# Expert blocks of 64 and 128 rows in turn, ordered by token count, and an activation of two VectorE operations

**Trace summary.** The page is one execution under the profiler, slowest core; times in us unless marked ns, Lnnn a source line. Parts: engine busy times, 40 slices in busy tenths (PEclk is TensorE's granted clock), DMA queues, the critical chain, the costliest instruction groups (busy, mean ns, idle before and its releaser), DMA issues.

```text
span 1562.1 us, 22575 instructions
## 1 busy us (share of the span) xinstructions
PE 1506.6 (96%) x8449; PEld 1179.3 (75%) x8449; DVE 1380.6 (88%) x1074; ACT 1006.1 (64%) x820; POOL 225.0 (14%) x236
## 2 busy tenths in 40 slices
PE   4999999998899999999999999999999999999996
PEld 2674468756688888888888888888888888888873
DVE  6888577487999999999999999999999999999997
ACT  4332433344577777777777777777777777777772
POOL 3343031000011111111111111111111111110061
PEclk9999999997999999999999999999999999999998
DMA  9788020216799999999999999999999999999992
GB/s 362 266 303 333 25 96 30 73 68 239 261 378 404 382 388 386 380 384 400 384 387 389 390 387 388 381 384 383 398 393 394 382 383 393 380 379 395 375 377 110
DMA packets 89144, 507.16 MB, mean 325 GB/s; under 512 B 11248, under 2 KB 12576, under 8 KB 37760
## 3 DMA queue, kind: packets, MB, share of 16 engines
q1 hardware_dynamic: 74256, 454.11, 74.3%
q0 software_dynamic: 9104, 34.08, 6.2%
q10 hardware_dynamic: 5728, 18.18, 2.9%
HBM read 477.51 MB, written 28.84 MB: 324 GB/s over the span
## 4 chain that ended last, share of the span: by engine, by line
PE 91%; DVE 5%; DMA 1%; ACT 1%; issue 1%; POOL 0%; SPq 0%; DVEq 0%; POOLq 0%; ACTq 0%
PE ps L2326 67%; PE ps L2342 2%; PE ps L1366 2%; PE ps L2305 2%; PE ps L1438 2%; PE ps L1352 2%; PE ps L1358 2%; PE ps L1355 2%; PE ps L1265 1%; DMA Wt<-in_ada_w 1%; PE ps L1360 1%; PE ps L2383 1%; PE ps L2315 1%; PE ps L2232 1%; PE ps L2249 1%
## 5 line engine op out<-in xcount | busy, mean ns | idle before, releaser
L1622 DVE TENSOR_TENSOR w_lo<-w_raw,w_hi 128x2048 fp32r<-128x2048 f32 x384 | 865.3, 2289 | 63.0 <-ACT w_hi L1616 59.2
L1616 ACT ACTIVATE w_hi<-w_raw 128x2048 fp32r<-128x2048 f32 x384 | 736.3, 1919 | 273.4 <-PE ps L2326 273.4
L2326 PE MATMUL ps<-w_hi,xTh 128*128 128x512 f32 x1024 | 406.2, 397 | 4.1 <-DVE xTl L2062 2.2
L2326 PE MATMUL ps<-w_lo,xTh 128*128 128x512 f32 x1024 | 400.0, 391 | 0.0
L2326 PE MATMUL ps<-w_hi,xTl 128*128 128x512 f32 x1024 | 275.0, 391 | 0.0
L2326 PEld LDWEIGHTS ps<-w_hi,xTh 128*128 128x128 f32 x1024 | 192.9, 188 | 51.2 <-issue 7.5
L2326 PEld LDWEIGHTS ps<-w_hi,xTl 128*128 128x128 f32 x1024 | 192.9, 188 | 40.5
L2326 PEld LDWEIGHTS ps<-w_lo,xTh 128*128 128x128 f32 x1024 | 192.8, 188 | 38.0
L2326 PE MATMUL ps<-w_hi,aTh 128*128 128x512 f32 x512 | 202.6, 396 | 0.0
L2326 PE MATMUL ps<-w_lo,aTh 128*128 128x512 f32 x512 | 199.5, 390 | 0.0
L1664 POOL TENSOR_TENSOR carried<-iotaE 128x1 f32<-128x1 f32 x64 | 27.9, 436 | 992.6 <-PE ps L2305 870.1
(11 more groups left out here) (425 smaller groups left out, 1590.6 us busy)
## 6 DMA issues: line engine op xcount, KB each, us to landing
w_raw<-in_moe_w_gu SPq DMA_DIRECT2D x256, 1024.0 KB, 6.6
w_raw<-in_moe_w_down SPq DMA_DIRECT2D x128, 1024.0 KB, 7.4
y_rows<-R ACTq DMA_DIRECT2D x30, 512.0 KB, 7.6
Wt<-in_ada_w SPq DMA_DIRECT2D x10, 1024.0 KB, 4.8
y_rows<-Wt POOLq DMA_DIRECT2D x1, 8704.0 KB, 24.6
Wt<-in_ada_w SPq DMA_DIRECT2D x16, 512.0 KB, 11.7
Wt<-in_w_in SPq DMA_DIRECT2D x4, 2048.0 KB, 9.7
R<-in_ada_w SPq DMA_DIRECT2D x6, 1024.0 KB, 8.3
```

The source lines that it names most:

```text
L1616: nc.scalar.activation(w_hi[:, at[-1] % HI_SLOTS, :], w_raw[:, at[-1] % RAW_SLOTS, :], ACT.Copy).then_inc(hi_rdy, 1)
L1622: nc.vector.tensor_tensor(w_lo[:, s, :], w_raw[:, s, :], w_hi[:, at[-1] % HI_SLOTS, :].bitcast(F32), ALU.subtract).then_inc(lo_rdy, 1)
L2326: ins = mm(ps[:, bank0 + c, :], x[:, k, :], w[:, 512 * (banks * i + c):512 * (banks * i + c) + 512], start=(first and i == 0 and x is xh a ...
```

**Starting point.**

| | before |
|---|---|
| median of 3 runs | 1565.62 us (1563.85 to 1565.75) |
| span of the profiled execution | 1562.1 us |
| PE busy | 1506.6 us (96%) |
| DVE busy | 1380.6 us (88%) |
| ACT busy | 1006.1 us (64%) |
| share of PE in the chain that ended last | 91%, of it line 2326 (the experts' matmuls) 67% |
| experts' stage, 440 to 1500 us | PE busy 1060.00, DVE 994.66, ACT 803.76 us, DMA share 0.98 |

**Task.**

```python
top_v, top_i = lax.top_k(logits, TOP_K)          # 512 tokens, TOP_K = 4, N_EXPERTS = 32
gates = jax.nn.softmax(top_v, axis=-1)
...
def expert_block(args):                          # x_blk: rows of one expert, 1024 wide
    x_blk, e = args
    gu = x_blk @ w_gu[e] + b_gu[e]               # w_gu[e]: 1024 x 2048
    gate = jnp.minimum(gu[:, :D_FF], SWIGLU_LIMIT)          # 7.0
    up = jnp.clip(gu[:, D_FF:], -SWIGLU_LIMIT, SWIGLU_LIMIT)
    act = (up + 1.0) * (gate * jax.nn.sigmoid(SWIGLU_ALPHA * gate))   # 1.702
    return act @ w_down[e] + b_down[e]           # w_down[e]: 1024 x 1024
```

**Patch.** Steps 2 to 29 take their experts in an order found on the chip. The 28 experts are ranked by their number of tokens. The 14 with the fewest take the even steps, with blocks of 64 rows; the other 14 take the odd steps, with blocks of 128 rows. An expert of the first kind with more than 64 tokens gets further blocks of 128 rows in the loop behind the last expert. The number of the expert is read from a table in each step.

A 64-row block has its high part in columns 0 to 63 of xTh and its low part in 64 to 127. One matmul multiplies both by the same weights, once with w_hi and once with w_lo. The result has high and low sums in two halves of the partitions; ScalarE moves a half across, VectorE adds. The second product of a 64-row block has as many matmuls as before.

In all steps the activation uses Silu, x * sigmoid(x), in place of Sigmoid, and two VectorE operations in place of three; the factor 1/1.702 is applied when the activation is copied out of its transpose. Further rows of y_rows are zeroed early in the kernel.

```diff
-MAXOV = 15
+MAXOV = 17
+SLO, SHI = 2, E - 2
+SMALLS = (SHI - SLO) // 2
+SB = BLK // 2
...
+            pool.dma_start(y_d[SLO * BLK:SHI * BLK, :].rearrange("(b w p) d -> w p b d", w=2, p=SB)[1],
+                           zero_src[0:SB].unsqueeze(1).to_broadcast([SB, SHI - SLO, D])).then_inc(y_zero, 16)
...
             with sp.Fori(1, E // 2) as m:
+                ids = [expert_at(sp, 2 * m + i) for i in (-1, 0, 1)]
                 for s in range(2):
                     for c in range(CHUNKS):
-                        load(sp, 2 * m + s if c < KT else 2 * m + (s - 1), c, lap(m, s, c))
+                        load(sp, ids[s + 1] if c < KT else ids[s], c, lap(m, s, c))
...
+            def move_parts(gu_end):
+
+                wait_used(act, gu_end)
+                mv = halves_of(sig_b)
+                s_.activation(mv[0:SB], ps[SB:P, 0:4:2, :], ACT.Copy).then_inc(moved, 1)
+                s_.activation(mv[SB:P], ps[0:SB, 1:4:2, :], ACT.Copy).then_inc(moved, 1)
+
+            def silu_small(i):
+                act.wait_ge(sum_rdy, i)
+                s_.activation(sig_b[:, 0:512], act_b[:, 0:512], ACT.Silu, scale=ALPHA).then_inc(sig_rdy, 1)
...
+                was_small = smalls is not None
+                if was_small:
+                    move_parts(before(KT - 1))
+                    xt_evac(n, e, small)
+                    silu_small(smalls)
+                else:
+                    silu(n - 1, before(KT - 1))
+                    xt_evac(n, e, small)
...
                 v.scalar_tensor_tensor(out=act_b, in0=sig_b, scalar=sat[:, 0:1], in1=act_b, op0=ALU.min,
-                                       op1=ALU.mult).then_inc(half_rdy, 1)
-                dve.wait_ge(half_rdy, n + 1)
-                v.scalar_tensor_tensor(out=two(act_b), in0=ps[:, 0:2, :], scalar=LIMIT, in1=two(act_b), op0=ALU.min,
                                        op1=ALU.mult).then_inc(act_rdy, 1)
...
+            def sums_small(i, gu_end):
+
+                mv, both_ = halves_of(sig_b), halves_of(act_b)
+                wait_used(dve, gu_end)
+                dve.wait_ge(moved, 2 * i)
+                v.tensor_tensor(both_[0:SB], ps[0:SB, 0:4:2, :], mv[0:SB], ALU.add)
+                v.tensor_tensor(both_[SB:P], ps[SB:P, 1:4:2, :], mv[SB:P], ALU.add).then_inc(sum_rdy, 1)
+
+            def swiglu_small(n, i):
+                gate, up_ = act_b[:, 0:512], act_b[:, 512:1024]
+                dve.wait_ge(sum_rdy, i)
+                v.tensor_scalar(up_, up_, 1.0 - LIMIT, 1.0 + LIMIT, ALU.max, ALU.min).then_inc(up_rdy, 1)
+                dve.wait_ge(sig_rdy, n + 1)
+                dve.wait_ge(up_rdy, n + 1)
+                v.scalar_tensor_tensor(out=gate, in0=sig_b[:, 0:512], scalar=sat[:, 0:1], in1=up_, op0=ALU.min,
+                                       op1=ALU.mult).then_inc(act_rdy, 1)
...
+            order_steps()
+            split_lo(dve, place(0, 0))
+            order_ids()
+            block_counts()
+            x_lo(0)
+            for c in range(1, KT):
                 split_lo(dve, place(0, c))
-                if c == 0:
-                    x_lo(0)
+                if c == 2:
+                    blocks()
...
+            def both_parts(at, k):
+
+                wait_made(pe, lo_rdy, at)
+                for c in range(4):
+                    cols_ = slice(512 * c, 512 * c + 512)
+                    mm(ps[:, c, :], xTh[:, k, :], w_hi[:, at[-1] % HI_SLOTS, cols_], start=False, stop=False)
+                    ins = mm(ps[:, c, :], xTh[:, k, :], w_lo[:, at[-1] % RAW_SLOTS, cols_], start=False, stop=(k == KT - 1))
+                ins.then_inc(w_used, 1)
...
-                bias(n, (half,))
+                bias(n, halves)
```

More of the change, by code:

```diff
@@ L219, in build @@
         row_of = sb("row_of", [P, 2, TT * TOPK], U32)
+        idI = sb("idI", [P, E], I32)
+        key_c = sb("key_c", [P, 1])
+        id_c = sb("id_c", [P, 1], BF16)
+        key = sb("key", [P, 1])
+        place_c = sb("place_c", [P, 3])
+        small_c = sb("small_c", [P, 1], BF16)
         early = ExitStack()
@@ L309, in build @@
         block_oh, block_t = [Rc(lo, lo + TT * TOPK * NB // 2).bitcast(BF16).rearrange("p (m j) -> p m j", j=NB)
-                             for lo in (19456, 19832)]
+                             for lo in (19456, 19848)]
         block_p = block_oh
@@ L316, in build @@
         pick = Rc(19832, 19832 + TT * TOPK * E).rearrange("p (m e) -> p m e", e=E)
+        cmp = Rc(13312, 13312 + MAXOV * E).rearrange("p (j e) -> p j e", e=E)
+        keys = Rc(13888, 13888 + E)
+        below = Rc(13920, 13920 + SHI - SLO)
+        small_r = Rc(13952, 13952 + E)
+        extra_r = Rc(13984, 13984 + E)
+        at_step_oh = Rc(14016, 14016 + HALF).bitcast(BF16)
+        both = Rc(14048, 14048 + TT * TOPK)
         iotaL = Rc(14336, 14336 + BLK)
@@ L674, in _ @@
             g.tensor_scalar(low_row[:, 1:2], low_row[:, 0:1], -2.0, 1.0, ALU.mult, ALU.add).then_inc(cst_pool, 1)
+            link(g.iota(idI[:], pattern=[[1, E]], base=0, channel_multiplier=0))
+            link(g.iota(id_c[:], pattern=[[0, 1]], base=0, channel_multiplier=1, allow_small_or_imprecise_dtypes=True))
+            link(g.iota(key_c[:], pattern=[[0, 1]], base=0, channel_multiplier=1, allow_small_or_imprecise_dtypes=True))
+            for first, mul in ((-SLO, 1), (SHI - 1, -1)):
+                link(g.affine_select(out=key_c[:], in_=key_c[:], compare_op=ALU.is_ge, fill=float(2 * E * S),
+                                     base=first, pattern=[[0, 1]], channel_multiplier=mul))
             for i, job in enumerate(SETS):
@@ L1543, in build @@
         sig_b, act_b = Rc(11264, 12288), Rc(12288, 13312)
+        halves_of = lambda buf: buf.rearrange("p (w c) -> p w c", w=2)
+        is_small = lambda n: SLO <= n < SHI and n % 2 == 0
+        smalls_to = lambda n: (n - SLO) // 2 + 1
+        total_e = ps[:, 7, TT * E:TT * E + E]
+        total_c = ps[0:E, 7, (TT + 1) * E:(TT + 1) * E + 1]
+        small_p = ps[:, 7, (TT + 2) * E:(TT + 3) * E]
+        ids_p = ps[0:1, 7, (TT + 3) * E:(TT + 4) * E]
         ysb = [Rc(15360, 16384), Rc(16384, 17408)]
@@ L1690, in _ @@
             pool.wait_ge(tok_rdy, 2)
-            with pool.Fori(1, E // 2) as m:
+            pool.wait_ge(ids_rdy, 1)
+            with pool.Fori(SLO // 2, SHI // 2) as m:
                 for s in range(2):
-                    gather(2 * m + s, s, 1)
+                    gather(2 * m + s, s, 1, expert_at(pool, 2 * m + s), BLK if s else SB)
+            for n in range(SHI, E):
+                gather(n, n % 2, 1, n)
             def rows(t, which, ks, sem_in):
@@ L1721, in _ @@
                 with pool.Fori(0, ov) as j:
-                    gather(E + j, 0, 0)
+                    gather(E + j, 0, 0, E + j)
                 pool.wait_ge(y_out[0], 16 * (E // 2 - 1) + 16 * ov)
@@ new lines, in xt_evac, with at_evac @@
+            def xt_evac(n, e, small=False):
+                act.wait_ge(xt_mm, n + 1)
+                s_.activation(sel[:], bsel[:, bass.ds(e, HALF + 1)][:, 0:HALF + 1:HALF], ACT.Copy,
+                              scale=0.5 if small else 1.0).then_inc(sel_rdy, 1)
+                (turned_small if small else turned)(n, xt_mm, xTh, xt_ev)
+            def at_evac(n, small=False):
+                (turned_small if small else turned)(n, at_mm, aTh, at_ev, 1.0 / ALPHA)
+            def move_parts(gu_end):
+                wait_used(act, gu_end)
+                mv = halves_of(sig_b)
+                s_.activation(mv[0:SB], ps[SB:P, 0:4:2, :], ACT.Copy).then_inc(moved, 1)
+                s_.activation(mv[SB:P], ps[0:SB, 1:4:2, :], ACT.Copy).then_inc(moved, 1)
@@ L1774, in sigmoid, with silu, y_store @@
+            def silu_small(i):
+                act.wait_ge(sum_rdy, i)
+                s_.activation(sig_b[:, 0:512], act_b[:, 0:512], ACT.Silu, scale=ALPHA).then_inc(sig_rdy, 1)
+            def silu(n, gu_end):
+                wait_used(act, gu_end)
+                s_.activation(sig_b.rearrange("p (b c) -> p b c", b=2), ps[:, 0:2, :], ACT.Silu, scale=ALPHA
                               ).then_inc(sig_rdy, 1)
-            def y_store(n, s, dn_end, stored, count=None):
+            def y_store(n, s, dn_end, stored, count=None, block=None, rows=BLK):
@@ L1781, in y_store @@
                 act.wait_ge(y_ev, n + 1 if count is None else count)
-                act.dma_start(y_d[bass.ds(n * BLK, BLK), :], ysb[s]).then_inc(y_out[s], 16)
+                first = n * BLK if block is None else block * BLK
+                act.dma_start(y_d[bass.ds(first, rows), :], ysb[s][0:rows, :]).then_inc(y_out[s], 16)
             act.wait_ge(p_mm, TT)
@@ L1790, in _ @@
             s_.activation(gm, gm, ACT.Exp).then_inc(gexp_rdy, 1)
-            s_.activation(sat[:], sat[:], ACT.Sigmoid, scale=ALPHA).then_inc(gexp_rdy, 1)
+            s_.activation(sat[:], sat[:], ACT.Silu, scale=ALPHA).then_inc(gexp_rdy, 1)
             xt_evac(0, 0)
@@ L1802, in y_keep, with step @@
```

(109 more changed lines are left out.)

143 lines of the change are left out of this document (82 added, 61 removed).

**Forecast.** TensorE was taken to bound the expert stage; pairs falling from 70.60 to 66.3 us save 14 times 4.3, 60 us, less about 5 for ordering, leaving 55: 1510 us, 8 times in 10 between 1488 and 1543.

**After the run.** Run time went down by 2.7%.

The kernel after takes 1524.64 us (median of 4 runs, 1519.53 to 1525.80) against 1565.68 us (4 runs, 1563.85 to 1566.52). The ratio is 0.9728, 95% interval 0.9709 to 0.9747: faster by 2.7%. The time lies inside the range, 14.6 us above the predicted 1510.

The account below looks back on a forecast made before the run.

Parts of the forecast that it names:

- TensorE's shorter work: Gate/up of a 64-row block: 8 matmuls a chunk, not 12; 32 fewer, 7.3 us off TensorE's work.
- The activation: VectorE's work in a pair: two third operations fewer, 2.45 us, and about 2.4 us less in halved ones.
- What the new limit is: In a pair, a small block waits for VectorE and a large one for TensorE, with only four high-part buffers.
- the doubt about the transfers: Weight transfers in a pair may be close to limiting: 27.1 MB less 0.5 takes 64 us at 414 GB/s.
- I take 66.3 us a pair: Length of one small and one large expert together in the expert stage, against 70.60 us before.
- the 60 us saved: Saving over the expert stage: 14 pairs times 4.3 us.
- 63.5 of VectorE's: VectorE's work for a pair, about 63.5 us, with 24 low parts of 2.29 us and two added additions of some 1.2.
- Every matmul was priced at 0.227 us: Gate/up products: 12 matmuls a chunk, one chunk every 2.72 us, so 0.227 us each.
- The short VectorE operations that order the experts: Ahead of the first expert: some 16 short VectorE operations, costing about 5 us.
- TensorE's work for a pair: One small and one large expert ask about 63.2 us of TensorE, after fewer matmuls and transposes and more bias matmuls.
- The way to a slower kernel: Behind the last expert: each small expert over 64 tokens adds 40 us or more; two give about 1610 us; slower 0.11.

**Why the prediction was right in direction and 15 us short in size.**

**The main cause of the outcome** is TensorE's shorter work, as forecast. Before, TensorE was busy in all of the 70.4 us that a pair of experts took. A block of 64 rows holds high and low rows side by side and needs 8 matmuls for each gate/up chunk in place of 12, 32 fewer a block, 7.3 us at 0.227 us each. With four matmuls added to each gate/up chunk of the small blocks and all else as in the kernel after, it took 1567.5 us, against 1524.6 with them gone and 1565.8 before. The whole gain hangs on them. It is smaller than 7.3 us a pair because VectorE then holds a stretch of each pair, and because the clock falls.

**The activation** was forecast as a smaller VectorE load, not as a gain of its own, and that was right. Alone in the kernel before it gave 1564.9 us against 1565.8 (ratio 0.9994, 0.9982 to 1.0005). With the third VectorE operation put back in the large blocks of the kernel after, it took 1525.2 us against 1524.6. That second case was not plain beforehand, since VectorE is now on the path; but in 12 of the 14 small steps (the steps of 64-row blocks) it stands still for 1.25 us, waiting for a high part, and takes the 1.22 us in there.

**What the new limit is** was forecast as a small block waiting for VectorE and a large one for TensorE, and the chain shows that. VectorE had 5% of it before and has 21% after. With half a low part left out of four chunks of each small step, the kernel took 1488.1 us. With 2 MB of each pair's 27 MB not loaded it took 1524.3, so the doubt about the transfers, put at 64 us a pair at 414 GB/s, was without cause at this pace. It need not stay so in a faster kernel: with the half low parts left out and pairs of 64.8 us, a transfer of about 10.5 us stands in the chain of waits of each of the 14 pairs, against one of 14 in the kernel after.

**The step that failed** is the pair's length, "I take 66.3 us a pair", and with it the 60 us saved. The 14 pairs of the kernel after took 67.4 us in the mean: 66.1 in three, 67.2 in the first, about 67.7 in nine, 68.7 in the second. Before they took 70.36 us. So the pairs gained 41.0 us and not 60. The 66.3 stood above 63.2 us of TensorE's work and 63.5 of VectorE's, with no sum for the waits between them and no term for the clock. A pair without a fall of the clock is 63.9 us of TensorE's work and 2.2 of waits, 66.1; that the forecast came so near to this was in part luck.

Three things make up the missing 19 us. The clock cost 1.59 us in ten pairs, 15.9 in all. The pair of before was read as 70.60 us, the width of a window set too wide: 14 times 0.24 is 3.4. The first two pairs, in which VectorE has 65.3 and 65.9 us to do in place of 63, and the last are longer by another 2.4 in all; 66.1 in place of 66.3 gives 2.5 back. Outside the pairs the profiled executions differ by 4.6 us lost ahead of the experts, 2.0 gained in their other steps (1.6 of it a fall of the clock in step 1 that only the kernel before had) and 0.9 gained behind them. That the kernel missed its forecast by 14.6 us and the clock took 15.9 is therefore partly chance.

Every matmul was priced at 0.227 us, and that price does not hold all the way. In the longer pairs the first eight or so matmuls of the large block come 0.427 us apart. Timeline of TensorE (the idle time before in brackets) at two large blocks of the kernel after, first a shorter pair, then a longer one:

```profile
965.72 0.50 PE L2481 MATMUL ps<-w_hi,xTh 128*128 128x512 f32 x1 [1.53 <-DVE w_lo L1652]
966.06 0.39 PE L2481 MATMUL ps<-w_lo,xTh 128*128 128x512 f32 x1
966.29 0.40 PE L2481 MATMUL ps<-w_hi,xTh 128*128 128x512 f32 x1
```

```profile
1031.82 0.66 PE L2481 MATMUL ps<-w_hi,xTh 128*128 128x512 f32 x1 [1.53 <-DVE w_lo L1652]
1032.28 0.63 PE L2481 MATMUL ps<-w_lo,xTh 128*128 128x512 f32 x1
1032.71 0.63 PE L2481 MATMUL ps<-w_hi,xTh 128*128 128x512 f32 x1
```

The windows around them give the granted clock (the first of the last three columns): 0.50 is 1.2 GHz, 1.00 is 2.4 GHz.

```profile
1028.80:1031.80 3.00, 1.19 (x10) 0.33 (x9) 2.95 (x3) 3.00 (x3) 0.00 (x0) 1.00 1.02 418
...
1032.80:1033.80 1.00, 1.00 (x4) 0.81 (x3) 1.00 (x1) 1.00 (x2) 0.00 (x0) 0.50 1.02 426
...
1036.20:1044.60 8.40, 8.40 (x40) 6.94 (x39) 7.47 (x4) 5.77 (x3) 0.00 (x0) 1.00 1.00 384
...
962.80:965.70 2.90, 1.06 (x10) 0.31 (x8) 2.85 (x3) 2.90 (x3) 0.00 (x0) 1.00 1.02 421
965.70:970.00 4.30, 4.28 (x19) 3.55 (x20) 4.30 (x3) 3.97 (x3) 0.00 (x0) 1.00 1.03 425
```

Ahead of both, TensorE had stood for 0.3 us, given eight short matmuls and stood for 1.53 us; the clock fell behind one and not behind the other. That the falls need this standing still is shown: with two float32 matmuls that nobody reads put into the 1.53 us, the kernel took 1507.3 us, the clock fell in none of the 14 pairs, and 11 of them took 66.1 us. The Trainium skill, "TensorE: Matmul & The Clock Gate", section "A second HAM failure mode: psum-queue depth-cycling", tells of a kernel whose short idle times between groups of matmuls made the clock swing between its two levels; by that rule the pairs come out long, and the trace agrees for 10 of 14.

**The smaller terms** came out near. The short VectorE operations that order the experts were put at 5 us ahead of the first expert; the first gate/up of step 1 starts 4.6 us later (421.57 and 426.16 us). No run has these operations alone, and in the six traces of kernels that order the experts this start varies from 424.15 to 429.81 us, so their price is not shown. TensorE's work for a pair was put at 63.2 us and reads 63.9 in the shorter kind.

**The way to a slower kernel**, an expert in a 64-row block with more than 64 tokens and so a further block behind the last expert, did not come: 32 blocks ran after, as before.

Left open: why the clock falls behind ten of fourteen waits that look alike; and what the pair would take if the large block's first high part were made ahead of the small activation, which was not tried. The number of falls need not be the same in every execution: three of the four of the kernel after had a mean granted clock of 0.974, the fastest (1519.5 us) one of 0.979.

**What to carry to other kernels.**

Where one engine is busy throughout and the next at 93%, price a cut in the first by the next engine's work in the stretch where the cut falls, not by its mean over the stage: here 7.3 us of matmuls brought 2.9 a pair. A tightly packed TensorE that begins to wait, even for 1.5 us, can lose as much again in its clock; look at the granted clock just behind each new wait, and try a matmul that nobody reads in the gap: here it brought 17.3 us though the large block started no earlier in its pair. An operation taken off an engine that is not on the path is worth nothing, and may still be worth nothing when the engine has come to the path, if it stands still just behind that place.

**What the runs showed of the hardware.**

The granted clock fell to 1.2 GHz for 3 to 4 us behind a wait of 1.5 to 1.7 us in 10 of 14 cases, and stayed at 2.4 GHz in the 4 others, with like rows ahead of them. With four of VectorE's low parts of each small step halved, the wait was still there in all 14 pairs (1.4 to 1.7 us), most of the smaller waits ahead of it were gone, and the clock fell in one pair. So the last wait alone did not decide it. As those pairs were shorter too, 64.8 us, whether the smaller waits or the rhythm of the pairs made the difference is not shown.

Transfers of weights ran at 421 GB/s over 20 us with a share of 1.01 and were still not the limit; loading 2 of a pair's 27 MB less left both kinds of pair as long as they were, 66.13 and 67.71 us. A share of the transfer engines near 1 was no sign of a limit in this kernel. With the low parts halved the share was the same 1.01 at 413 GB/s, and there a transfer stood in the chain of waits of every pair: the chain told the two cases apart, the share did not.
